# Gates of two pairs kept from the prompt attention to the last merge group of a hybrid decoder layer

### What is the reference?

```python
h = rmsnorm(x, norm_g).astype(x.dtype)
proj = h @ w_in
...
out_lru = (lru_seq.astype(x.dtype) * jax.nn.silu(lru_z)) @ w_lru_out
...
out_nsa = (o_nsa.astype(x.dtype) * jax.nn.silu(nsa_z)) @ w_nsa_out
...
out_dn = (o_dn.astype(x.dtype) * jax.nn.silu(dn_z)) @ w_dn_out

mg = jax.nn.sigmoid(merge_g.astype(f32)).reshape(B, T, N_BRANCH, D_MODEL)
merged = mg[:, :, 0] * out_lru + mg[:, :, 1] * out_nsa + mg[:, :, 2] * out_dn
y = merged.astype(x.dtype) @ w_out
return x + y.astype(x.dtype), ...
```

### What does the change do?

Two pairs of branch 1 (chunks 8, 9 and 10, 11) get their gate products ahead of branch 2: they are drawn in the prompt attention, where the number of steps to draw rises from 120 to 152 and the limit moves by 14 units. Their gates are written to the first four chunks of `zs`, which branch 0 no longer needs, instead of `sg`. In the last group the four `ow` units of chunks 8 to 11 then run without products of their own, chunk by chunk, between the products of chunk 12 and its `ow` units. SyncE issues two gate weights ahead of the sample attention, and both halves of `w_out` together, ahead of the `ow` weights of chunks 10 to 15.

```diff
--- before.py
+++ after.py
@@ -210,13 +210,26 @@
     return [(kind, c, n, "A" if n in "12" else "V") for n in PRODUCTS]
 
 
+KEPT = (8, 10)
+KEPT_ORDER = [(0, 0), (0, 1), (1, 0), (1, 1)]
+
+
+def merges(c):
+    return [("ow", c + t, h, "V") for t, h in (KEPT_ORDER if c in KEPT else MERGE_ORDER)]
+
+
+
+MG_ORDER = (*range(0, 8, 2), *KEPT, *range(16, 24, 2), 12, 14)
 UNITS = ([("sm", 0, 0, "V"), ("lx", 0, 0, "V"), ("lx", 1, 0, "V"), ("lx", 2, 0, "V"),
           ("sm", 0, 1, "V"), ("lx", 0, 1, "V"), ("lx", 1, 1, "V"), ("lx", 2, 1, "V"), ("lx", 3, 0, "V"), ("lx", 3, 1, "V")]
          + [unit_ for c in range(0, 4, 2) for unit_ in products("lz", c)]
          + [("dc", c, h, "A") for c in range(12) for h in range(2)]
          + [unit_ for kind, n in (("q", 4), ("kv", 6), ("nz", 4), ("dz", 4)) for c in range(0, n, 2) for unit_ in products(kind, c)]
-         + [unit_ for br in (0, 2, 1) for j in range(0, 8, 2)
-            for unit_ in products("mg", 8 * br + j) + [("ow", 8 * br + j + t, h, "V") for t, h in MERGE_ORDER]]
+         + [unit_ for c in range(0, 8, 2) for unit_ in products("mg", c) + merges(c)]
+         + [unit_ for c in KEPT for unit_ in products("mg", c)]
+         + [unit_ for c in range(16, 24, 2) for unit_ in products("mg", c) + merges(c)]
+         + products("mg", 12) + [unit_ for c in (*KEPT, 12) for unit_ in merges(c)]
+         + products("mg", 14) + merges(14)
          + [("wo", p, n, "A" if n == "1" else "V") for p in range(2) for n in PRODUCTS] + [("wo", 2, "0", "V")])
 FIRST, LAST = {}, {}
 for _i, _u in enumerate(UNITS):
@@ -231,7 +244,7 @@
 U_PAIR = AHEAD + len(MERGE_ORDER)
 RING, OWR = 2, 2
 SLOTS = ([(kind, c) for kind, n in (("lx", 4), ("lz", 4), ("dc", 12), ("q", 4), ("kv", 6), ("nz", 4), ("dz", 4)) for c in range(0, n, GT)]
-         + [("mg", 8 * br + j) for br in (0, 2, 1) for j in range(0, 8, GT)])
+         + [("mg", c) for c in MG_ORDER])
 SLOT_OF = {(kind, c + t): (g, t) for g, (kind, c) in enumerate(SLOTS) for t in range(GT)}
 OW_OF = {8 * br + j: 8 * i + j for i, br in enumerate((0, 2, 1)) for j in range(8)}
 PARTS = [4 if kind in ("q", "nz") else 1 for kind, _ in SLOTS]
@@ -604,6 +617,10 @@
                 at = PAR["kn"][0]
                 queue.dma_start(prow[at:at + 3, half * HD:(half + 1) * HD],
                              at_layer("nsa_k_norm", l).rearrange("a b d -> (a b) d")).then_inc(s["par_in"], 16)
+
+        def gate_at(c, place):
+
+            return hh(zs[:, c - KEPT[0] + place // 2], place % 2) if c in KEPT else sg[:, place]
 
         def chunk_half(kind, c, h):
 
@@ -748,11 +765,13 @@
                 weights(l * NS + 24)
                 out_weights(l * NO + 8)
                 out_weights(l * NO + 9)
+                weights(l * NS + 25)
+                weights(l * NS + 26)
                 sp.wait_ge(s["a_p"], past["a_p"] + N_UNIT)
                 window_keys(1)
                 window_values(1)
                 for k2 in range(DEC_BATCH // 2):
-                    weights(l * NS + 25 + k2)
+                    weights(l * NS + 27 + k2)
                     if k2 < DEC_BATCH // 2 - 1:
                         sp.wait_ge(s["s_t"], past["s_t"] + 6 * (k2 + 1))
                         cached_keys(k2 + 1)
@@ -767,14 +786,10 @@
                             window_values(b)
                 sp.wait_ge(s["s_pv"], past["s_pv"] + DEC_BATCH // 2)
                 w_out = at_layer("w_out", l).rearrange("a (j p) c -> p (a j) c", p=P)
-                for g in (29, 30):
-                    weights(l * NS + g)
-                    for o in range(2):
-                        out_weights(l * NO + 18 + 2 * (g - 29) + o)
-                    sp.dma_start(wout[:, :, (g - 29) * 512:(g - 28) * 512], w_out[:, :, (g - 29) * 512:(g - 28) * 512])\
-                        .then_inc(s["wo_in"], 16)
-                out_weights(l * NO + 22)
-                out_weights(l * NO + 23)
+                for h in range(2):
+                    sp.dma_start(wout[:, :, h * 512:(h + 1) * 512], w_out[:, :, h * 512:(h + 1) * 512]).then_inc(s["wo_in"], 16)
+                for o in range(18, 24):
+                    out_weights(l * NO + o)
                 if l == 0:
                     for k in range(4):
                         sp.dma_start(xr[k], dram["x_prompt"][0, k * P:(k + 1) * P, :]).then_inc(s["xr_in"], 16)
@@ -1359,7 +1374,7 @@
 
                 for slot in range(N_SLOT):
                     if slot % 2 == 0:
-                        fill(spread(120, (N_SLOT + 1) // 2, slot // 2), u0 + U_MG2 + AHEAD)
+                        fill(spread(152, (N_SLOT + 1) // 2, slot // 2), u0 + U_MG2 + AHEAD)
                     if slot < N_UNIT and slot % 2 == 0:
                         if slot:
                             pe.wait_ge(s["a_p"], past["a_p"] + slot)
@@ -1602,7 +1617,7 @@
                         if gate[0] == "mg" and gate[2] in "543":
                             act.wait_ge(s["pv"], taken(u - 1, "V"))
                             place = {"5": 3, "4": 2, "3": 1}[gate[2]]
-                            A(sg[:, place], sg[:, place], ACT.Tanh, scale=0.5).then_inc(s["th_ok"], 1)
+                            A(gate_at(gate[1], place), sg[:, place], ACT.Tanh, scale=0.5).then_inc(s["th_ok"], 1)
                         kind, c, h, who = UNITS[u % N_ALL]
                         if who != "A":
                             continue
@@ -1629,7 +1644,7 @@
                             ins = A(sg[:, 0], ps, ACT.Copy)
                         elif kind == "mg":
                             act.wait_ge(s["pv"], taken(u, "V"))
-                            ins = A(sg[:, 0], ps, ACT.Tanh, scale=0.5)
+                            ins = A(gate_at(c, 0), ps, ACT.Tanh, scale=0.5)
                         else:
                             ins = A(chunk_half(kind, c, 0), ps, ACT.Copy)
                         ins.then_inc(s["pa"], 1)
@@ -2021,11 +2036,11 @@
                             br, j = c // 8, c % 8
                             place = PLACE[(j % 2, h)]
                             if place:
-                                pair = (0, 2, 1).index(br) * 4 + j // 2
+                                pair = MG_ORDER.index(c - c % 2)
                                 dve.wait_ge(s["th_ok"], u // N_ALL * 36 + 3 * pair + 4 - place)
                             else:
                                 dve.wait_ge(s["pa"], taken(u, "A"))
-                            dst, gate = hh(mT[:, j], h), sg[:, place]
+                            dst, gate = hh(mT[:, j], h), gate_at(c - c % 2, place)
                             if br == 0:
                                 ins = stt(out=dst, in0=gate, scalar=1.0, in1=ps, op0=ALU.add, op1=ALU.mult)
                             else:
@@ -2040,6 +2055,8 @@
                                 dve.wait_ge(s["pv"], taken(u, "V"))
                                 if merged(u):
                                     dve.wait_ge(s["mg_ok"], merged(u))
+                                if merge and MG_ORDER[MG_ORDER.index(c) - 1] in KEPT:
+                                    dve.wait_ge(s["th_ok"], u // N_ALL * 36 + 3 * MG_ORDER.index(c))
                                 add(sg[:, 1], ps, sg[:, 0]).then_inc(s["pv"], 1)
                                 weight_sum(u // N_ALL, k)
                                 continue

```

### What did one profiled run look like?

One profiled execution on the slowest core, in us unless ns is written; L12 is line 12 of the kernel. 1 busy time (PEld: TensorE's weight loads), 2 busy tenths in 40 slices (PEclk: granted clock), 3 DMA queues, 4 the chain that ended last, 5 costly groups with the idle time before them and its releaser, 6 DMA issues.

```text
span 1813.8 us, 28708 instructions
## 1 busy us (share of the span) xinstructions
PE 1759.3 (97%) x10942; PEld 1256.7 (69%) x10942; DVE 1007.4 (56%) x2360; ACT 523.1 (29%) x1171; POOL 90.5 (5%) x133
## 2 busy tenths in 40 slices
PE   7999999999999999999999999999999999999999
PEld 5777788775655577777467777888756555777763
DVE  2749664545765555535337496565357555554453
ACT  3142412014366522210112424120144664221100
POOL 0000201002200000000000002010112000000000
PEclk9999999999999999999999999999999999999999
DMA  6312311124530145646042233020245211465411
GB/s 213 109 47 70 99 48 33 39 65 126 139 99 29 36 118 165 184 124 189 1 167 70 70 69 100 25 48 25 64 141 157 65 36 36 138 190 138 163 64 52
DMA packets 196527, 170.02 MB, mean 94 GB/s; under 512 B 49248, under 2 KB 186898, under 8 KB 195942
## 3 DMA queue, kind: packets, MB, share of 16 engines
q1 hardware_dynamic: 192164, 150.11, 28.7%
q0 software_dynamic: 4064, 18.03, 3.0%
q10 hardware_dynamic: 162, 0.05, 0.0%
HBM read 153.66 MB, written 21.71 MB: 97 GB/s over the span
## 4 chain that ended last, share of the span: by engine, by line
PE 78%; DVE 12%; issue 3%; ACT 3%; SPq 3%; DMA 1%; ACTq 0%; POOL 0%; DVEq 0%
PE PS L990 51%; PE PS L908 5%; DVE arena L1953 3%; PE PS L1370 2%; PE PS L1383 2%; DVE arena L1878 2%; PE PS L1210 1%; PE PS L1192 1%; PE PS L1439 1%; SPq L696 1%; PE PS L1212 1%; DVE ws L1884 1%; PE PS L1096 1%; PE PS L1224 1%; DVE arena L1957 1%
## 5 line engine op out<-in xcount | busy, mean ns | idle before, releaser
L990 PE MATMUL PS<-hT,ring 128*128 128x288 f32 x2384 | 630.6, 410 | 6.2 <-ACT sg L1632 3.2
L990 PEld LDWEIGHTS PS<-hT,ring 128*128 128x128 f32 x2384 | 440.7, 190 | 134.3 <-issue 11.0
L990 PE MATMUL PS<-tt,ws 128*128 128x288 f32 x736 | 205.6, 412 | 8.6 <-DVE sg L2032 4.4
L990 PE MATMUL PS<-zs,owr 128*128 128x288 f32 x768 | 209.1, 413 | 2.4 <-DVE sg L1884 1.5
L990 PEld LDWEIGHTS PS<-zs,owr 128*128 128x128 f32 x768 | 137.9, 190 | 48.6 <-issue 12.3
L990 PEld LDWEIGHTS PS<-tt,ws 128*128 128x128 f32 x736 | 133.0, 190 | 51.5 <-issue 8.0
L908 PE MATMUL PS<-con,arena 128*128 128x128 f32 (+5 forms) x950 | 145.2, 278 | 13.7 <-DMA arena<-in_nsa_k_norm 10.7
L908 PEld LDWEIGHTS PS<-con,arena 128*128 128x128 f32 (+5 forms) x950 | 108.6, 139 | 71.7 <-issue 42.9
L1881 DVE TENSOR_TENSOR sg<-PS,sg 128x288 f32<-128x288 f32 (+1 forms) x148 | 69.4, 469 | 156.9 <-PE PS L990 151.1
L1629 ACT ACTIVATE sg<-PS 128x288 f32<-128x288 f32 x46 | 18.6, 405 | 316.2 <-PE PS L990 316.2
L990 PE MATMUL PS<-tt,ring 128*128 128x288 f32 x368 | 102.5, 411 | 0.4 <-DVE sg L1881 0.4
(11 more groups left out here) (332 smaller groups left out, 2163.1 us busy)
## 6 DMA issues: line engine op xcount, KB each, us to landing
ring<-in_w_in SPq DMA_DIRECT2D x54, 1024.0 KB, 5.4
arena<-in_cache_nsa_kv SPq DMA_DIRECT2D x128, 192.0 KB, 2.7
ring<-in_w_in SPq DMA_DIRECT2D x32, 256.0 KB, 4.5
arena<-in_state_nsa_win SPq DMA_DIRECT2D x32, 256.0 KB, 3.3
arena<-in_cache_nsa_kv SPq DMA_DIRECT2D x128, 64.0 KB, 1.9
arena<-in_w_out SPq DMA_DIRECT2D x4, 2048.0 KB, 8.4
out_win_sample<-in_state_nsa_win POOLq DMA_DIRECT2D x2, 4032.0 KB, 23.1
arena<-in_x_prompt SPq DMA_DIRECT2D x8, 512.0 KB, 5.5
```

Of the source, the lines that this page charges most:

```text
L990: ins = mm(to, w, x, start=start, stop=stop, skip_group_check=True)
```

### How long did it take before?

| what | value |
|---|---|
| time, median of 3 runs | 1815.94 us (1815.12 to 1819.0) |
| the profiled execution: time / span | 1815.6 us / 1813.8 us |
| TensorE matmul busy | 1759.3 us (97%) |
| VectorE busy | 1007.4 us (56%) |
| ScalarE busy | 523.1 us (29%) |
| granted TensorE clock, mean | 0.999 |
| chain that ended last, by engine | PE 78%, DVE 12%, issue 3%, ACT 3% |

### What happened to the run time?

About level: a run takes 0.24% more time than it did.

The changed kernel takes 1820.8 us, median of 11 runs (1818.91 to 1821.42), beside 1815.78 us for the kernel before (11 runs): a ratio of 1.0024, 95% interval 1.0016 to 1.0032. That is slower by 0.24%. The profiled execution has a span of 1819.0 us, 5.2 us more than before.

A forecast was written before the change was run, and what follows sets the result against it. TensorE was taken to set the pace. Per layer, 5 us of new tail stalls less 2.5 us of attention waits gave +5 us over two layers, less about 1 us for fewer group changes: 1820 us, range 1808 to 1830.

The forecast's parts named there:

- No matmul is removed; work that only changes place brings nothing.: Whole change: 14 product units (56 steps, 27 us per layer) leave the last group; moving them gains nothing by itself.
- The attention gives back about half of TensorE's 5 us of waits, 2.5 us per layer.: Prompt attention: the added steps fill half of TensorE's waits of about 5 us per layer, gaining about 2.5 us.
- Feared delays by VectorE's added weight sums: Prompt attention: VectorE's added weight sums lengthen the chains TensorE waits on, so only half the waits were counted as gain.
- Chunk 10's weights queue behind the output weights: 3.2 us.: New tail: 4 MB of output weights go ahead of chunk 10 on the same queue, a stall of about 3.2 us.
- Chunk 13 is freed one unit ahead of its use: 1.8 us.: New tail: chunk 13, freed one unit ahead against a 3.1 us landing behind two issues, adds about 1.8 us.
- 24 steps fall into the first sample pair: First sample pair: of 56 moved steps the prompt attention takes 32 and this pair the other 24, with no cost given.
- Less 1 us for fewer changes between merge and product groups.: Merge and product groups: fewer changes between them save about 1 us over the whole run.
- The sum: Whole kernel: two layers of (5 - 2.5) give +5 us, less about 1 us, so 1820 us.
- slower, by over 0.2%: Whole kernel: the outcome class of a time more than 0.2% above the kernel before, given a chance of 0.45.
- The strongest way to the other side: Tail and attention: chunk requests don't queue behind output weights, only chunk 13 stalls, 1810 us; faster by over 0.2%: 0.33.

### Why was the prediction right?

**The main cause.** The kernel became 5.0 us slower because its new tail runs twelve merge units (four steps of TensorE each, which project a mixer's output) in a row through two weight buffers, with 4 MB of output weights queued ahead of all but the first two chunks' weights. By the starts of the stages the tail costs 10.6 us in the two layers, and what lies ahead of it gives back 5.5. TensorE waits for the third chunk's weights (1.69 us in layer 0, 2.75 us in layer 1) and for the sixth's (1.81 and 1.58 us), and in layer 1 runs at half clock for some microseconds after the longer wait, which costs another 1.8 us (11.71 us for work that takes 9.94 in layer 0). With the output weights issued behind the sixth chunk's weights and nothing else changed, the first of the two waits is gone and the kernel takes 1816.08 us, as the kernel before (ratio 0.9997, 0.9988 to 1.0006). With the merge units of the fifth and sixth chunk done chunk by chunk instead, the second is gone and it takes 1817.38 us (ratio 1.0006, 0.9997 to 1.0015).

**"No matmul is removed; work that only changes place brings nothing."** Right for the steps themselves: 56 steps (27.2 us) left the tail of each layer and came back in the prompt attention and in the first sample pair (the first of the sample attention's four steps).

**"The attention gives back about half of TensorE's 5 us of waits, 2.5 us per layer."** Right in kind and nearly in size: 3.2 us of wait went per layer (2.4 to 0.4 us for the exponentials, 1.2 us to nothing ahead of TensorE's transposes), the 1.5 us for the gated output stayed. Feared delays by VectorE's added weight sums don't show in the attention's waits. With the attention drawing 120 steps as before (and the tail ordered so that it waits for no merge weights), 2.4 and 1.2 us came back exactly. Layer 1 gave more: the trace before has a half-clock episode behind one of these waits, which costs 1.6 us beside the same work in layer 0, and the trace after has none there.

**"Chunk 10's weights queue behind the output weights: 3.2 us."** The mechanism is right, the size too large for a wait by itself: 1.69 and 2.75 us. With the 1.8 us at half clock they come to 6.2 us in two layers, where 6.4 had been forecast; that the half clock, which the forecast didn't have, fills the gap is luck. I had the 4 MB land 15.5 us after their request, from 8.4 us for each half (twice that would be 16.8), and chunk 10 ready 17 us after it. The 4 MB came at 360 to 400 GB/s, and TensorE went on with chunk 10 15.6 us after their request in layer 0 and 16.6 in layer 1. The Trainium skill, page "DMA: Bandwidth & Descriptors", section "Queues, rings and completion order", says that the copies issued by SyncE share one ring on each DMA engine and that a ring's descriptors are consumed in order. The trace agrees: chunk 10 was requested at 812.89 us, none of its 512-byte packets was among the 810 that moved between 811 and 815.3, and TensorE could go on at 818.43, 5.5 us after the request, where with nothing ahead of it the same request held up nobody.

**"Chunk 13 is freed one unit ahead of its use: 1.8 us."** Right: 1.81 and 1.58 us, and none once it had two units.

**"24 steps fall into the first sample pair", at no cost.** This step failed. 18 did (in layer 0 the attention drew 76 matmul instructions more, that is 38 steps and not 32), and they shifted the pair's products behind VectorE's long softmax chain: a new wait of 2.0 us per layer, and in layer 0 a half-clock episode behind it (6.32 us for work that takes 4.94 in layer 1). The timeline of VectorE there shows the empty-out that TensorE waits for, at 669.39, behind two pieces of softmax of 1.29 us each:

```profile
666.87 1.29 DVE L1896 TENSOR_TENSOR arena<-PS,arena 128x512 f32<-128x512 f32 x2
668.19 1.29 DVE L2526 TENSOR_REDUCE sm<-arena 128x1 f32<-128x1088 f32 x1
669.39 0.44 DVE L1899 TENSOR_TENSOR sg<-sg,PS 128x288 f32<-128x288 f32 x1
```

It was paid back in part, by 1.3 us per layer, mostly because the pages and merge weights of the fourth pair now come in time (0.7 and 0.3 us of wait in layer 0 before, none after). SyncE, which takes about 40 us to issue a pair's pages and merge weights, falls behind TensorE by some 3 us in each pair (36.7 us), and what counts is how long before the second pair it can begin to ask for its pages: 27.5 us before, 29.6 and 28.2 us after, for the wait in the first pair lies within this time. With 176 steps in the attention, so that none spilled, the 2.0 us went; but this time was 27.5 us again, the pages and weights of the fourth pair were waited for, 5.1 us in all, the wait for the gated output grew by 1.2 us per layer, and the kernel took 1824.9 us. So the spill is a trade and no plain loss. It isn't the length of the first pair that helps: with 120 steps in the attention it was longest (51.5 us), the pages were asked for 25.3 us ahead, and they were late by 2.0 and 1.5 us.

**"Less 1 us for fewer changes between merge and product groups."** The waits behind the merge additions did fall by 1.1 us (6.5 to 5.4 us), but in the first sample pair, not in the tail where I had put them.

**The sum.** 2 x (5 - 2.5) - 1 gave 1820 us against 1820.8. By the traces the tail cost 4.0 and 6.6 us (I said 5), all that lies ahead of it gave 0.9 and 4.6 us (I said about 3). That the total comes so close is luck in part: the wait in the first sample pair and the half clock were missing from it, and so were the waits that went in the later pairs, and these cancel. The outcome also lies near the edge of what I had called slower, by over 0.2%: it is 0.24%, interval 0.16% to 0.32%.

**The strongest way to the other side**, 1810 us if requests don't queue behind the output weights, is ruled out: with these issued later and nothing else changed, the wait for chunk 10 went. But even without any wait for merge weights (the output weights issued behind the sixth chunk's, and the fifth and sixth chunk merged one after the other) the kernel took 1815.2 us, no faster than before (ratio 0.9999, 0.999 to 1.0008). By its trace, what the attention gives is spent on the 2.0 us in the first sample pair, and on output weights that are then late themselves, 2.3 us of wait in layer 0; no run took these two away together.

### What carries over to other kernels?

Work taken out of a stage that TensorE fills leaves that stage's transfers less time: before products are moved away from between merge units, compare a buffer's landing (here 2.9 us and two issues of about 0.65 us) with the work that is left between its release and its use (3.9 us when the merge units go chunk by chunk, 1.9 us when they alternate between two chunks). A large load that is needed late, issued ahead of small ones that are needed soon on one queue, holds them up until it is through; in the kernel before, the same order put in alone cost nothing that shows (1816.54 us beside 1816.39), since 13.6 us of products covered it. Where one queue's issuing is slower than the compute that it feeds, the lead that it starts with decides how late its last transfers come: 27.5 us of lead were too few here, 28.2 enough. Moving steps to fill one engine's waits pays only what those waits were, here 3.2 us per layer, for 27 us of moved work.

### What did the runs show of the hardware that was not expected?

A short wait of TensorE can cost nearly as much again. Behind the wait of 2.75 us the granted clock of the next slices is half, 1.2 instead of 2.4 GHz:

```profile
1716.00:1718.00 2.00, 0.23 (x1) 0.26 (x2) 0.00 (x0) 0.00 (x0) 0.00 (x0) 1.00 0.50 140
1718.00:1720.00 2.00, 2.00 (x7) 1.42 (x7) 0.00 (x0) 0.00 (x0) 0.00 (x0) 0.66 0.00 0
1720.00:1722.00 2.00, 2.00 (x6) 1.43 (x5) 0.83 (x2) 0.00 (x0) 0.00 (x0) 0.50 0.00 0
1722.00:1724.00 2.00, 2.00 (x10) 1.58 (x9) 0.47 (x2) 0.00 (x0) 0.00 (x0) 0.99 0.00 0
```

The trace before has one such episode between its first and last matmuls, behind its 1.74 us wait for exponentials in layer 1, the trace after two, the one with `w_out` issued later none. Beside the same work in the other layer they cost 1.6 us before, and 1.4 us (first sample pair) and 1.8 us (tail) after. It doesn't follow from the wait alone: a wait of 1.98 us in the first sample pair is followed by half clock in layer 0 and by full clock in layer 1 of the same execution. Over the eight traces of this case TensorE pauses 27 times for 1.65 us or more; half clock follows 8 times, behind five of the six pauses longer than 2.4 us and three of the 21 shorter ones. The Trainium skill, page "TensorE: Matmul & The Clock Gate", section "What's actually happening", describes these two levels as set by how busy TensorE has lately been; the trace agrees in so far as 0.50 stands behind 2.75 us without matmuls, and no run here shows why of two equal waits only one is followed by it. It goes with a spread between runs of one kernel: with the output weights issued behind the sixth chunk's and the fifth and sixth chunk merged one after the other, runs at a mean granted clock of 1.000 took 1813.4 to 1815.5 us and those at 0.997 took 1817.9 to 1818.5 us.
